# First projections before the second tile's last transposes, seven unread matmuls, and squares shared with VectorE

**Trace summary.** The page is one execution under the profiler, slowest core; times in us unless marked ns, Lnnn a source line. Parts: engine busy times, 40 slices in busy tenths (PEclk is TensorE's granted clock), DMA queues, the critical chain, the costliest instruction groups (busy, mean ns, idle before and its releaser), DMA issues.

```text
span 1038.4 us, 15386 instructions; the slowest of 8 cores (1033.8 to 1038.4 us)
## 1 busy us (share of the span) xinstructions
PE 956.9 (92%) x5475; PEld 450.4 (43%) x5571; DVE 575.9 (55%) x819; ACT 390.7 (38%) x600; POOL 208.3 (20%) x282
## 2 busy tenths in 40 slices
PE   0499999999999999999989999999999999999993
PEld 0444444444444444444434444444444444444443
DVE  0427858685868786868876512244212243253656
ACT  3467545454545454545357611100111100234233
POOL 3000222132221211113554210000100001113213
PEclk9799999999999999999989999999999999999997
DMA  9970563676363533123702352200622203120222
GB/s 213 185 202 1 79 106 43 103 103 82 52 119 98 131 103 51 18 44 53 121 11 31 52 81 41 34 8 1 92 41 41 41 1 45 27 82 1 82 82 82
DMA packets 44650, 72.25 MB, mean 70 GB/s; under 512 B 19600, under 2 KB 21904, under 8 KB 42528
## 3 DMA queue, kind: packets, MB, share of 16 engines
q0 software_dynamic: 21600, 45.36, 28.7%
q1 hardware_dynamic: 22976, 25.91, 8.2%
HBM read 108.15 MB, written 8.45 MB: 112 GB/s over the span
## 4 chain that ended last, share of the span: by engine, by line
PE 77%; DVE 10%; issue 4%; DMA 4%; ACT 3%; POOL 1%; DVEq 0%; ACTq 0%; POOLq 0%
PE psum L964 29%; PE psum L584 25%; PE psum L977 14%; PE psum L906 5%; DVE rden L761 4%; DMA wadaB<-w_ada_l 4%; PE psum L736 2%; PE psum L712 1%; DVE cv L659 1%; DVE nrm L762 1%; DVE pT L724 1%; PE psum L468 1%; DVE cv L667 1%; DVE h L527 1%; DVE u L647 1%
## 5 line engine op out<-in xcount | busy, mean ns | idle before, releaser
L584 PE MATMUL psum<-h,ws 128*128 128x512 bf16 (+1 forms) x1695 | 360.7, 363 | 12.3 <-issue 5.7
L964 PE MATMUL psum<-h,fws 128*128 128x512 bf16 x1379 | 305.4, 380 | 1.5
L584 PEld LDWEIGHTS psum<-h,ws 128*128 128x128 bf16 x1744 | 160.3, 98 | 182.2 <-issue 30.6
L964 PEld LDWEIGHTS psum<-h,fws 128*128 128x128 bf16 x1408 | 138.2, 98 | 169.0 <-issue 5.1
L972 DVE TENSOR_TENSOR mg<-psum,sg 128x512 bf16<-128x512 f32 x88 | 60.7, 690 | 198.6 <-PE psum L964 193.5
L969 ACT ACTIVATE sg<-psum 128x512 bf16<-128x512 f32 x88 | 52.4, 597 | 308.6 <-PE psum L964 300.0
L977 PE MATMUL psum<-mg,fwo 128*128 128x512 bf16 (+1 forms) x747 | 152.4, 363 | 1.7 <-DVE mg L972 1.0
L761 DVE RECIPROCAL rden<-rden 128x256 f32<-128x256 f32 x64 | 111.9, 1749 | 13.9 <-ACT rden L759 13.1
L984 DVE SCALAR_TENSOR_TENSOR xres<-psum,modc,xres 128x512 f32<-128x512 f32 (+1 forms) x104 | 73.8, 710 | 78.2 <-PE psum L977 77.5
L775 POOL TENSOR_TENSOR mg<-nrm,cv 128x256 bf16<-128x256 f32 x64 | 54.0, 844 | 304.2 <-DVE nrm L764 156.7
L977 PEld LDWEIGHTS psum<-mg,fwo 128*128 128x128 bf16 x760 | 74.3, 98 | 79.2 <-issue 1.5
(11 more groups left out here) (89 smaller groups left out, 691.4 us busy)
## 6 DMA issues: line engine op xcount, KB each, us to landing
ws<-w_in_l POOLq DMA_DIRECT2D x50, 256.0 KB, 5.8
fws<-w_fi_l POOLq DMA_DIRECT2D x44, 256.0 KB, 4.9
wadaB<-w_ada_l POOLq DMA_DIRECT2D x20, 512.0 KB, 7.6
xres<-xtok SPq DMA_DIRECT2D x8, 1024.0 KB, 11.0
xres<-xt SPq DMA_DIRECT2D x8, 1024.0 KB, 6.1
out<-xres SPq DMA_DIRECT2D x12, 512.0 KB, 3.0
fwo<-w_fo_l POOLq DMA_DIRECT2D x22, 256.0 KB, 6.7
wadaA<-w_ada_l POOLq DMA_DIRECT2D x4, 512.0 KB, 23.0
```

Of the source, the lines that this page charges most:

```text
L584: P.op("pe", [lambda e, k=k: e.matmul(bank(b)[:, 0:n], lhsT=WS[s * 1024 + k * 128, s * 1024 + (k + 1) * 128], rhs=hk(k, col, n), start=(k ...
L964: P.op("pe", [lambda e, k=k, w=w, wo=wo, b=b: e.matmul(bank(b), lhsT=w[wo + k * 128, wo + (k + 1) * 128], rhs=hk(k, 128 + tt * 512, 512), ...
```

**Timings so far.**

| what | value |
| --- | --- |
| time, median of 3 (range) | 1040.62 us (1040.14 to 1040.85) |
| profiled execution: time; span of its slowest core | 1040.1 us; 1038.4 us |
| busy: PE, DVE, ACT, POOL | 956.9 (92%), 575.9 (55%), 390.7 (38%), 208.3 (20%) us |
| chain that ended last, by engine | PE 77%, DVE 10%, issue 4%, DMA 4%, ACT 3% |
| PE busy in 75.60:79.10 and 87.70:100.00 us | 2.63 of 3.50 and 10.98 of 12.30 us |
| PE busy in 79.10:87.70 us | 8.59 of 8.60 us |
| one square pass of 128x1024 with its read, on ACT; on DVE | 1.05 + 0.19 us; 1.22 + 0.08 us |

**Reference program.**

```python
mod = (jax.nn.silu(c) @ w_ada[l] + b_ada[l])[:, None, :]
sh1, sc1, ga1, sh2, sc2, ga2 = jnp.split(mod, N_MOD, axis=-1)
h = rms_norm(x, g_mix[l]) * (1 + sc1) + sh1
z = h @ w_in[l] + b_in[l]
q, k, v, conv_b, conv_c, conv_x, gate_a, gate_c = jnp.split(z, splits, axis=-1)
attn = sliding_window_sink_attention(q, k, v, sinks[l])
conv = conv_b * causal_depthwise_conv(conv_c * conv_x, conv_w[l])
merged = jax.nn.sigmoid(gate_a) * attn + jax.nn.sigmoid(gate_c) * conv
x = x + ga1 * (merged @ w_out[l])
h = rms_norm(x, g_ffn[l]) * (1 + sc2) + sh2
g_part, u_part = jnp.split(h @ w_ffn_in[l], 2, axis=-1)
x = x + ga2 * ((jax.nn.silu(g_part) * u_part) @ w_ffn_out[l])
return rms_norm(x, g_final)
```

**Change tried.** It moves the transposes of the second half of tile 1 from before the first projections to behind the K and V projections of tile 0. It adds seven 128x512 matmuls that write PSUM bank 2 and that nothing reads; they follow the read of the modulation product in the same bank. In `prep` VectorE squares two of the four blocks of tiles 2 and 3 instead of one, and tile 3 gets a buffer of its own, `xn3`, over part of `mg`.

```diff
--- before.py
+++ after.py
@@ -341,6 +341,7 @@
     XN0 = buf("xn0", A_AT + 12320, 4096, BF16)
     XNH = buf("xnH", A_AT + 20512, 1024, BF16)
     XN = buf("xn", A_MG + 4096, 4096, BF16)
+    XN3 = buf("xn3", A_MG + 12288, 4096, BF16)
     XN1 = buf("xn1", A_AT + 28704, 4096, BF16)
     WA = [buf("wadaA", A_MG, 8192, BF16), buf("wadaB", A_MG + 16384, 8192, BF16)]
     MROW = buf("mrow", A_X, 1024, F32)
@@ -529,13 +530,13 @@
                              cost=0.1 + n * 0.00073, **io)
 
         def prep(tt):
-            xn = XN if tt == 2 else XN1
-            stats(X, tt * 4096, 4, 1 + 4 * tt, xn, ("act", "act", "act", "dve"))
+            xn = XN if tt == 2 else XN3
+            stats(X, tt * 4096, 4, 1 + 4 * tt, xn, ("act", "dve"))
             roots(1 + 4 * tt, 4)
             scale(X, tt * 4096, 4, 1 + 4 * tt, xn, ("dve", "act", "dve", "dve"))
 
         def turned(tt):
-            turn(XN if tt == 2 else XN1, 4, 128 + 512 * tt, None, ("dve", "act") if tt == 2 else ("dve",))
+            turn(XN if tt == 2 else XN3, 4, 128 + 512 * tt, None, ("dve", "act") if tt == 2 else ("dve",))
 
         stats(X, 0, 4, 1, XN0)
         stats(XH, 0, 1, 0, XNH)
@@ -561,12 +562,13 @@
         P.op("dve", lambda e: e.scalar_tensor_tensor(out=A1.t[:], in0=MODC[8, 16], scalar=1.0, in1=cst(O_GMIX, 8), op0=ALU.add, op1=ALU.mult),
              reads=[MODC.iv(8, 16), cst_iv], writes=[A1.iv()], cost=0.2)
         mods_cols(0, WA[1], 0)
+
+        P.op("pe", [lambda e: e.matmul(bank(2), lhsT=XN0[0, 128], rhs=XN0[0, 512], start=True, stop=True) for _ in range(7)],
+             reads=[XN0.iv()], writes=[pv_(2)], cost=3.0)
         turn(XN0, 4, 128, (4, 5, 6, 7), ("dve", "act"))
         turn(XNH, 1, 0, (3,), ("dve",))
         turn(XN1, 4, 640, (0, 1), ("act", "dve"), (0, 1))
         rot[0] = 1
-        turn(XN1, 4, 640, None, ("dve", "act"), (2, 3))
-
 
         uses = {zi: 4 for zi in range(NZ + 8)}
         for zi in [0, 1] + [2 + 6 * c + which for c in range(8) for which in (2, 3)]:
@@ -839,6 +841,7 @@
                 for t in range(4):
                     seq += order_t[t]
                     if t == 0:
+                        seq.insert(1, lambda: turn(XN1, 4, 640, None, ("dve", "act"), (2, 3)))
                         seq.append(lambda: (k_tile(0, 128), v_tile(0, 128)))
                         seq += conv[0:2]
                         seq.append(lambda: prep(2))
```

**Predicted.** TensorE was taken to bound the kernel from about 50 us on (92% busy). A net 1.9 to 2.4 us at the start plus 0.4 to 1 us from squares and buffer led to 1037.9 us, range 1036.2 to 1039.9.

**Outcome.** Change in run time: -0.31%.

The changed kernel takes 1037.87 us (median of 14 runs) against 1040.16 us for the kernel before beside it. The ratio is 0.9969, 95% interval 0.9961 to 0.9977; it leaves out three runs after and one before that the chip ran in a slower state, and without them the medians are 1036.72 and 1040.16 us. 0.31% of 1040.16 us is 3.2 us. The profiled execution took 1038.8 us.

A forecast was written before the change was run, and what follows sets the result against it.

The forecast's parts named there:

- The seven matmuls cost nothing, since they fill a wait.: Before the first K projection: seven unread matmuls from 46.5 end near 49.5 us, just when the first tile is ready.
- The first K projection ends 3.1 to 3.6 us sooner, since it starts sooner and the clock is back near 50 to 51 us.: At the start: K ends near 51.5 to 52 instead of 55.1 us, the clock returning near 50 to 51 instead of 55.
- The moved transposes, now in the dense stream, give back 1.2 us.: After the first projections: sixteen transposes, formerly in idle time, cost 0.61 us for eight at full clock, 1.2 us in all.
- Net 1.9 to 2.4 us at the start.: At the start: K's gain of 3.1 to 3.6 us less 1.2 us for the transposes.
- TensorE's own order, with transposes ahead of the projections, is what holds up the start.: Before first K at 51.73 us: eight second-tile transposes, a 3.01 us wait for PSUM bank 3, then the last eight.
- The squares and the buffer give 0.4 to 1 us.: Tiles 2 and 3: ScalarE loses a 1.06 us pass and 0.19 us read each; 2.2 us TensorE idle, 0.4 to 1 counted.
- The 0.96 us wait of a square pass for the gate buffer: In the preparation: one pass waited 0.96 us for space shared with gate and denominator buffers; the new buffer no longer shares it.
- What is gained early carries to the end.: From about 50 us on: TensorE is 92% busy, so moving its first dense projection earlier should carry to the end.

**Why the predicted time was right, and where its sum was not.**

The main cause of the 3.2 us is the operation of seven unread matmuls, by two effects. Left out of the changed kernel, the whole gain is gone (ratio to the kernel before 0.9999, interval 0.9990 to 1.0008): the first effect is worth 1.0 to 1.4 us there, the second 1.8 us, and the second needs tile 3's own buffer too. Two marks are used below: the first x eviction, where ScalarE empties the first projection of conv_x, and the modulation-row matmul, the first matmul of the modulation rows, in the second channel group.

- The first effect is the clock. Before, TensorE worked in pieces with gaps of about 3 us at the start, and the granted clock came back 8.70 us after the last modulation matmul, on the mean of the eight cores. With the seven it came back at 5.31 us, so that K and V took 4.30 us instead of the 5.80 us that they took on the same core without the seven. Without the seven the first x eviction came 1.38 us later, with one matmul of 8 columns in their place 1.03 us later; up to there the order of instructions is the same in all three. Put alone into the kernel before, the seven brought it 1.87 us sooner.
- The second effect was not in the prediction at all. The seven stand in the list scheduler's model with 3.0 us, and this fixes another order of instructions around tiles 2 and 3. With the 3.0 us declared and only 8 columns executed, the stretch from the first x eviction to the modulation-row matmul took 93.14 us, as in the changed kernel (93.13); without the operation it took 94.94, and in the kernel before 94.79. The better order needs tile 3's own buffer: with the old preparation put back into the changed kernel the stretch took 94.56 us. The difference is idle time of TensorE: on the six cores whose traces have all matmuls it idled 2.74 us in this stretch before and 1.17 after, 2.75 with the buffer but without the operation, 2.83 with the operation alone. Why the buffer and the order gain only together was not taken apart further.

In one execution of the changed kernel the clock came back between 3.97 and 6.09 us after the last modulation matmul, depending on the core. The Trainium skill ("TensorE: Matmul & The Clock Gate", "What's actually happening") says that the point at which the clock rises varies by ±500 ns, because the monitor's cycle does not start with the kernel. The trace agrees that it varies, but by more, 2.12 us between the first and the last core; no run here shows the reason.

Point by point, with what the prediction said:

- *The seven matmuls cost nothing, since they fill a wait.* Right. The first K projection starts 3.5 us after the last modulation matmul with the seven and 3.6 us without.
- *The first K projection ends 3.1 to 3.6 us sooner, since it starts sooner and the clock is back near 50 to 51 us.* The term was too large: the first K eviction came 2.36 us sooner (8.74 to 6.38 us). Most of K still ran at the low clock, which returned 5.3 us after the last modulation matmul on the mean; the forecast was 4 to 5 us after it.
- *The moved transposes, now in the dense stream, give back 1.2 us.* Right: the gain was 2.57 us at the V eviction and 1.26 us at the q eviction, so 1.31 us went there. Sixteen took 1.06 us.
- *Net 1.9 to 2.4 us at the start.* Measured 1.49 us at the first x eviction (18.22 to 16.73).
- *TensorE's own order, with transposes ahead of the projections, is what holds up the start.* This is the step that failed. With the transposes put back into the changed kernel the time was 0.9973 of the kernel before, inside the interval of the changed kernel, and the modulation-row matmul stood 109.62 us after the last modulation matmul, against 109.86. Without the seven, the move starts K 1.75 us sooner (5.36 to 3.61 us), but K, V and the moved transposes use it up: the x eviction comes at 18.11 instead of 18.22 us.
- *The squares and the buffer give 0.4 to 1 us.* Measured 1.66 us behind the x eviction, by the buffer and the new order together and not by the squares, which the prediction put first. With only the squares put back the kernel took 0.9962 of the time before, and its modulation-row matmul came 0.22 us sooner than with the squares shared; with tile 3 moved back into the shared buffer as well it came 1.57 us later than that, of which 1.14 us were left at the last projection. The 0.96 us wait of a square pass for the gate buffer, which the prediction named, went with the buffer and came back with its undoing.
- *What is gained early carries to the end.* Right: from the modulation-row matmul to the last projection the mean is 338.2 us before and 338.1 us after.

So the forecast of 1037.9 us was met because a start that was put 0.4 to 0.9 us too high and a middle that was put 0.7 to 1.3 us too low made up for each other. That it agrees with the median of 1037.87 us to 0.03 us is luck: by the ratio the changed kernel stands at 1036.9 us, a gain of 3.2 us where the forecast was 2.7 us below the 1040.62 us that it started from.

**What to carry to other kernels.**

Where TensorE must wait anyway and dense work follows, unread matmuls in the wait are worth trying: put alone into this kernel they let the clock return 4.0 us sooner (8.70 to 4.68 us after the last modulation matmul) and delayed no projection. Where a list scheduler orders a kernel, an added operation changes the order through its declared cost; an experiment that keeps the cost and takes away the work separates the two. Look at shared buffer space before the load of an engine: a buffer of its own gave 1.1 to 1.6 us here, sharing the squares nothing clear.

**What the runs showed of the hardware that was not expected.**

Between 535 and 549 us, where TensorE passes from the output projection to the FFN with gaps, the clock falls on some cores and not on others of the same execution. After the change, cores 4 and 2 (PEclk is the granted clock):

```profile
core 4: us, PE busy (x) PEld busy (x) DVE busy (x) ACT busy (x) POOL busy (x), PEclk, DMA share, GB/s
535.00:549.00 14.00, 10.98 (x38) 4.19 (x37) 10.09 (x12) 7.61 (x12) 6.71 (x6) 0.76 0.00 0
...
core 2: us, PE busy (x) PEld busy (x) DVE busy (x) ACT busy (x) POOL busy (x), PEclk, DMA share, GB/s
535.00:549.00 14.00, 11.25 (x53) 5.15 (x54) 12.50 (x18) 10.13 (x16) 8.91 (x7) 1.00 0.00 0
```

Cores 4 and 7 had 0.76 here; from their last projection to the end they took 541.0 us against 538.1 to 538.2 on the six cores at 1.00, and they set the span: 1037.1 and 1036.4 us against 1030.9 to 1032.4. So 2.9 us of a core's time went with the fall. It is not new with the change: in the profiled execution before, four of the eight cores had 0.76 or 0.88 here; with one small matmul in place of the seven all eight did. The rest of the difference in span is the end of the last modulation matmul, which waits for the loads of `w_ada`: it stood between 44.8 and 47.8 us on the eight cores, and latest on cores 4 and 7. The two together can account for the spread of the eleven runs behind the ratio, 1035.5 to 1038.8 us; that is not shown, since only one of them has a trace. The marks, counted from that matmul as means of eight cores, separated the causes better than the ratios.
